# Shift and scale of the first norm summed on TensorE in four column groups, from weights loaded by rows

## The chip, the cores and the metric

The kernel runs on one core of a Trainium2 chip. The metric is the device time of one execution in microseconds (us). Five engines work from their own instruction queues and meet in semaphores: PE (TensorE; PEld is its weight load), DVE (VectorE), ACT (ScalarE), POOL (GpSimd) and SP (SyncE, which here only issues DMAs). A wait in a queue holds everything behind it on that queue.

## What is computed

One block of an encoder, 256 tokens of width 1024, float32:

```python
mod = c @ w_ada + b_ada                      # 1024 -> 6144
sh1, sc1, g1, sh2, sc2, g2 = split(mod, 6)   # 1024 each
h = rms_norm(x, norm_mix_g) * (1 + sc1) + sh1
proj = h @ w_in                              # 3080 columns: cb, cc, cu, z, xbc, dt_raw (8)
y_a = cb * causal_dwconv(cc * cu)            # short convolution branch
y_b = ssd(z, silu(causal_dwconv(xbc)), softplus(dt_raw + bias), ...)   # state space branch
x = x + g1 * (concat(y_a, y_b) @ w_out)
h = rms_norm(x, norm_ffn_g) * (1 + sc2) + sh2
x = x + g2 * moe_ffn(h, ...)                 # router, one shared expert, top 8 of 64 experts
out = rms_norm(x)
```

## The kernel before

Weights pass through a ring of slots in SBUF. Four of them serve the stage before the experts. `LOADS` lists its loads in order, each as (what, piece, slot); SP goes through the list, and at each entry waits until the slot's last user is done, so that one wait holds all later loads. The user is given as a count on a semaphore: `ada_acc` counts pieces of w_ada used up, `proj_mm` counts projections done, `mix_ps` quarters of the out-projection.

The conditioning `mod` is made in eight pieces of 768 columns. w_ada's 1024 rows lie eight to a partition. For each piece DVE adds up `MOD += ccol[k] * w[k]` for k = 0 to 7 (line 871, `ada(j)`), which leaves 128 partial sums a column. The sum over the partitions is made on PE: for the first norm 16 matmuls, each with 128 columns of `MOD` as the stationary operand and one column of ones (line 1296), give shift and scale with channels as partitions; for the other four vectors `mod_rows(r)` (line 1405) multiplies 512 columns of `MOD` by a matrix of ones, which gives the row on all partitions, and ACT copies it back (line 735). The bias is put into row 0 of `MOD` by ACT (lines 664, 665).

The first two pieces are loaded in halves, the third in two parts (`FIRST` = 512 columns first). The order of the queue is w_ada 0, x, w_ada 1, the first part of w_ada 2, the late part of w_in's last piece, the rest of w_ada 2, the rest of that w_in piece, and so on by `LOADS`.

With shift and scale at hand, DVE forms h (transposed by PE, line 1287) in eight instructions (line 895). The time step `dt_raw` is then made with the eight heads as rows and the tokens as columns: w_in's eight columns stationary, 256 tokens moving (line 1305), copied by ACT (line 693) and transposed back by PE behind the first projection (line 1312). DVE goes on with softplus and the decay.

24 projections of 128 channels follow on PE (line 1325) in `ORDER`, with the smaller matmuls of the state space branch put behind certain ones: after the 16th and 17th `cs_rows` (line 1351; the first waits for dt·x, line 956), after the 18th `c_dot_b`, after the 20th `y_heads`, after the 22nd `y_squares` (line 1376, waits for DVE's line 1004). Then `mod_rows` 0 to 5, and the out-projection (line 1441) in four quarters (t, h), with the transposes of the second norm's h2 for t = 0 (line 1416) before the last. The first quarter waits in four steps for DVE's convolution branches (lines 1017 to 1023).

DVE's program runs: the step, `ada(2)` rest and `ada(3)`, three convolutions, `ada(4)`, three convolutions, two more, `ada(5)`, dt·x, decay rows, C·B, the weighted scores (line 992), `ada(6)`, the skip product (line 999), gate and squares (lines 1003, 1004), the branch's norm, four short-convolution branches, `ada(7)`, then the residual (lines 1032, 1034) and the second norm (lines 1039 to 1049).

The router and a sort of the experts by load follow. SP reads the sorted order from memory (line 511) and streams the experts' 3 MiB each through five slots; only expert 0 is loaded before the sort.

## Time and profile before

| | us |
|---|---|
| median of 3 runs (lowest, highest) | 706.77 (706.59, 708.68) |
| profiled execution | 708.67 |
| its span, first to last instruction | 706.9 |
| PE busy | 642.9 (91%) |
| DVE busy | 293.1 (41%) |
| ACT busy | 130.7 (18%) |
| mean DMA rate | 355 GB/s |

The page gives busy time by engine over the span; a timeline gives for each merged group of instructions its start, its length, what it does as output<-inputs with shapes, and in brackets how long the engine was idle before it and what released it. Matmul instructions in float32 come in twos. "PEclk" in a window is the granted TensorE clock as a share of full speed.

### The profile page before, as it was taken

How to read it: one execution, taken by the hardware profiler on the slowest of the kernel's cores; microseconds unless marked ns; L12 is line 12 of the kernel's file. 1: busy time of each engine (PE TensorE's matmuls, PEld its weight loads, DVE VectorE, ACT ScalarE, POOL GpSimd, SP SyncE). 2: the span in 40 equal slices, each digit the busy share in tenths (PEclk: the TensorE clock that was granted, in tenths of full speed). 3: DMA queues.
4: the chain of work that ended last, by engine and by line, in shares of the span. 5: the costliest groups of instructions: out<-in, count | busy, mean ns of one | idle time of the engine just before them, and what ended most of it. 6: DMA issues, size and time to landing. Idle time of an engine off the chain costs nothing.

```text
span 706.9 us, 11349 instructions
## 1 busy us (share of the span) xinstructions
PE 642.9 (91%) x4206; PEld 374.9 (53%) x4206; DVE 293.1 (41%) x775; ACT 130.7 (18%) x278; POOL 43.4 (6%) x223
## 2 busy tenths in 40 slices
PE   0469999999998899999999999999999999997882
PEld 0448886854544555556545565455554555553440
DVE  4649996778274233231332313323233232331115
ACT  3501123031320111111111111111111111111112
POOL 7000000000201000000000000000000000000000
PEclk9999999999999999999999999999999999999997
DMA  7998699724029999999999999999999999999951
GB/s 232 395 386 313 246 353 373 292 108 178 1 86 424 420 421 421 419 421 420 420 421 418 423 420 420 422 420 422 420 419 420 420 420 420 421 420 420 420 228 61
DMA packets 46010, 250.72 MB, mean 355 GB/s; under 512 B 4673, under 2 KB 7809, under 8 KB 20993
## 3 DMA queue, kind: packets, MB, share of 16 engines
q1 hardware_dynamic: 44434, 248.59, 86.6%
q10 hardware_dynamic: 1520, 1.39, 0.6%
q8 instruction: 35, 0.57, 0.3%
q14 instruction: 21, 0.17, 0.1%
HBM read 248.91 MB, written 1.05 MB: 354 GB/s over the span
## 4 chain that ended last, share of the span: by engine, by line
PE 67%; DVE 17%; DMA 12%; issue 1%; ACT 1%; ACTq 1%; SPq 0%; DVEq 0%
PE PS L1529 10%; PE PS L1525 9%; PE PS L1535 9%; PE PS L1508 8%; DVE MOD L871 7%; DMA ring<-in_we_up_dram 7%; PE PS L1583 5%; DMA ring<-in_w_ada_dram 5%; PE PS L1561 5%; PE PS L1557 5%; PE PS L1566 4%; PE PS L1579 2%; PE PS L1544 2%; PE PS L1325 1%; PE PS L1471 1%
## 5 line engine op out<-in xcount | busy, mean ns | idle before, releaser
L1167 DVE SCALAR_TENSOR_TENSOR arena<-arena,gate,PS 128x128 f32<-128x128 f32 (+1 forms) x48 | 17.9, 373 | 176.6 <-ACT arena L786 176.6
L1529 PE MATMUL PS<-ring,arena 128*64 128x256 f32 x736 | 88.4, 391 | 0.0
L1325 PE MATMUL PS<-hT,ring 128*128 128x256 f32 x384 | 84.8, 380 | 0.0
L1325 PEld LDWEIGHTS PS<-hT,ring 128*128 128x128 f32 x384 | 72.5, 190 | 11.1 <-issue 1.6
L1178 DVE TENSOR_TENSOR YLO<-PS,YHI 128x512 fp32r<-128x512 f32 x57 | 39.4, 691 | 93.3 <-ACT YHI L797 93.3
L871 DVE SCALAR_TENSOR_TENSOR MOD<-ring,ccol,MOD 128x768 f32<-128x768 f32 (+2 forms) x72 | 66.9, 930 | 13.1 <-ACT MOD L664 6.7
L1535 PE MATMUL PS<-ring,arena 128*32 128x256 f32 x1024 | 64.4, 403 | 7.5 <-DMA ring<-in_we_up_dram 7.5
L1508 PE MATMUL PS<-G,H2HI 128*128 128x256 f32 (+1 forms) x256 | 69.5, 307 | 1.3 <-ACT arena L777 0.7
L1525 PE MATMUL PS<-ring,arena 128*128 128x512 f32 x144 | 66.4, 612 | 0.6 <-issue 0.6
L1529 PEld LDWEIGHTS PS<-ring,arena 128*64 128x64 f32 x736 | 49.6, 134 | 31.7 <-issue 2.1
L797 ACT CAST YHI<-PS 128x512 fp32r<-128x512 f32 x57 | 33.5, 587 | 169.3 <-PE PS L1561 79.7
L1508 PE MATMUL PS<-G,H2LO 128*128 128x256 f32 (+1 forms) x256 | 62.1, 278 | 0.0
L1508 PEld LDWEIGHTS PS<-G,H2HI 128*128 128x128 f32 x256 | 48.5, 190 | 14.6 <-issue 10.4
L1535 PEld LDWEIGHTS PS<-ring,arena 128*32 128x32 f32 x1024 | 33.0, 112 | 38.1 <-issue 16.8
L786 ACT ACTIVATE arena<-PS 128x128 f32<-128x128 f32 (+1 forms) x48 | 14.3, 299 | 203.5 <-PE PS L1529 75.2
L1159 DVE COPY arena<-PS 128x512 f32<-128x512 f32 (+1 forms) x32 | 20.3, 633 | 75.1 <-PE PS L1508 75.1
L1508 PEld LDWEIGHTS PS<-G,H2LO 128*128 128x128 f32 x256 | 48.7, 190 | 2.7 <-issue 2.3
L1525 PEld LDWEIGHTS PS<-ring,arena 128*128 128x128 f32 x144 | 26.8, 191 | 33.7 <-issue 33.7
L1561 PE MATMUL PS<-ring,arena 128*64 128x512 f32 x184 | 44.6, 605 | 0.0
L1583 PE MATMUL PS<-YHI,SCAT 64*128 64x512 f32 x156 | 34.8, 443 | 2.6 <-DVE YLO L1178 2.6
L1557 PE MATMUL PS<-ring,arena 128*128 128x512 f32 x72 | 35.6, 617 | 1.4 <-DVE YLO L1178 1.3
L630 POOL COPY rcur<-rankm 128x2 f32 x63 | 12.5, 199 | 366.4 <-PE PS L1487 332.6
(255 smaller groups left out, 623.5 us busy)
## 6 DMA issues: line engine op xcount, KB each, us to landing
ring<-in_we_gate_dram SPq DMA_DIRECT2D x64, 1024.0 KB, 18.1
ring<-in_we_up_dram SPq DMA_DIRECT2D x64, 1024.0 KB, 20.7
ring<-in_we_down_dram SPq DMA_DIRECT2D x64, 1024.0 KB, 19.3
ring<-in_w_ada_dram SPq DMA_DIRECT2D x5, 3072.0 KB, 11.4
ring<-in_w_in_dram SPq DMA_DIRECT2D x3, 3072.0 KB, 18.0
ring<-in_w_ada_dram SPq DMA_DIRECT2D x4, 1536.0 KB, 15.8
ring<-in_w_out_dram SPq DMA_DIRECT2D x1, 3072.0 KB, 18.7
ring<-in_w_ada_dram SPq DMA_DIRECT2D x1, 2048.0 KB, 26.0
```

The lines of the kernel that those rows point to most:

```text
L797: act.copy(y_part(YHI, p, h), bank(5)).then_inc(yhi_ready, 1)
L871: ins = dve.scalar_tensor_tensor(out=dst, in0=w[:, k, c0:c1], scalar=ccol[:, k:k + 1], in1=dst, op0=ALU.mult, op1=ALU.add)
L1178: dve.tensor_tensor(y_part(YLO, p, h), bank(5), y_part(YHI, p, h).bitcast(F32), ALU.subtract).then_inc(ylo_ready, 1)
L1325: mm = pe.matmul(PS[:, 2 + q % QB, 0:TOK], w[:, k, (m % 6) * P:(m % 6) * P + P], hT[:, k, :], start=(k == 0), stop=(k == KD - 1))
L1508: m = pe.matmul(PS[:, xt_bank(n), 256 * half:256 * half + w], h2[:, t, k * P:(k + 1) * P], G[:, i % 2, t, 0:w], start=(t == 0 and part_no ...
L1525: m = pe.matmul(bank(6).rearrange("p (a c n) -> p a c n", a=2, c=FT), xt[:, k, :], gu_cols(w[0], k), start=(k == 0), stop=(k == KD - 1))
L1529: m = pe.matmul(PS[64 * c:64 * c + 64, 6, 0:FE].rearrange("p (a n) -> p a n", a=2), xt[:, k, :], gu_cols(w[0], k, c), start=(k == 0), stop ...
L1535: m = pe.matmul(PS[32 * g:32 * g + 32, 6, 0:FE].rearrange("p (a n) -> p a n", a=2), xt[:, k, 32 * sub:32 * sub + 32], gu_cols(w[sub], k, c ...
L1557: m = pe.matmul(bank(5), HTT[:, p % 2, cc * P:(cc + 1) * P], w[0][:, cc, 512 * half:512 * half + 512], start=(cc == 0), stop=(cc == FT - 1))
L1561: m = pe.matmul(PS[64 * c:64 * c + 64, 5, :], HTT[:, p % 2, 64 * cc:64 * cc + 64], w[0][:, cc, 512 * c:512 * c + 512], start=(cc == 0), st ...
L1566: m = pe.matmul(PS[32 * g:32 * g + 32, 5, :], HTT[:, p % 2, 64 * cc + 32 * sub:64 * cc + 32 * sub + 32], w[sub][:, cc, 512 * c:512 * c + 5 ...
L1583: m = pe.matmul(bank(2 * t + c), SCAT[64 * c:64 * c + 64, p % 2, t * P:(t + 1) * P], y[64 * c:64 * c + 64, 0:512], start=False, stop=True, ...
```

## The change

- `LOADS`: w_ada now comes in nine pieces, three for each third (2048 columns) of the matrix: the k rows 0 to 2, 3 to 5 and 6 to 7 of every partition. w_in's piece 2 goes ahead of w_ada 3; the last piece, 8, is appended. The halves and the split third piece are gone.
- Shift and scale of the first norm: PE multiplies the rows of pieces 0 to 2 itself (`ada_rows`): ccol's column k broadcast to 32 columns is stationary, 512 columns of weights move, for four column groups g of 32 PSUM partitions. The bias comes by four broadcast DMAs on ACT's queue, DVE adds it (`mod1`), and four matmuls against every 32nd column of the identity turn the rows into columns.
- The other two thirds stay with DVE, as six pieces of two or three products of 2048 columns. Their places in DVE's program are those of the old pieces 2/3, 4, 5, 6, 7.
- The time step is formed with tokens as rows: hT stationary, eight columns of w_in moving; copy and transposes are gone.
- `mod_rows` 4 and 5 move from before the out-projection to behind its first quarter. A row of a third waits for all pieces of that third.

```diff
 A, I, O, S = "ada", "in", "out", "shared"
-LOADS = [(A, 0, 0), (A, 1, 1), (A, 2, 2), (I, 3, 3), (A, 3, 1), (I, 2, 0), (A, 4, 2), (I, 1, 1), (A, 5, 2),
-         (I, 0, 3), (A, 6, 2), (O, 0, 0), (S, 0, 1), (A, 7, 2), (O, 1, 3)]
-FIRST_SLOT = 2
+LOADS = [(A, 0, 0), (A, 1, 1), (A, 2, 2), (I, 3, 3), (I, 2, 0), (A, 3, 1), (A, 4, 2), (I, 1, 1), (A, 5, 2),
+         (I, 0, 3), (A, 6, 2), (O, 0, 0), (S, 0, 1), (A, 7, 2), (O, 1, 3), (A, 8, 2)]
+ADA_COLS = 2 * D
+ADA_K = [(0, 3), (3, 6), (6, 8)]
 OUT_K = [(0, 6), (6, 8)]
 OUT_ORDER = [4, 5, 6, 7, 2, 3, 0, 1]
 ORDER = [21, 22, 23, 18, 19, 20, 16, 17, 12, 13, 14, 15, 8, 9, 10, 11, 6, 7, 4, 5, 2, 3, 0, 1]
-FIRST = 2 * D - 2 * PIECE
 CONVS = [5, 6, 7, 2, 3, 4, 0, 1]
 LATE = 384
 NQ = len(ORDER)
...
         def ada_w(n):
-            return ring[:, slot_of(n), 0:KD * PIECE].rearrange("p (k n) -> p k n", k=KD)
+            k0, k1 = ADA_K[LOADS[n][1] % 3]
+            return ring[:, slot_of(n), 0:(k1 - k0) * ADA_COLS].rearrange("p (k n) -> p k n", n=ADA_COLS)
         def load_no(what, j):
             return [load[:2] for load in LOADS].index((what, j))
...
             sp.dma_start(ccol[:], c[0].rearrange("(p k) -> p k", p=P)).then_inc(ccol_in, 16)
-            sp.dma_start(brow, b_ada[0:1, :]).then_inc(bada_in, 16)
-            user = {3: (bias_in_mod, 2)}
-            nada = nin = 0
+            user = {}
+            nin = 0
             for n, (what, j, s) in enumerate(LOADS):
                 if s in user:
                     sp.wait_ge(*user[s])
                 if what == A:
-                    nada += 1
-                    user[s] = (ada_acc, nada)
-                    src = w_ada[0, :, PIECE * j:PIECE * j + PIECE].rearrange("(p k) n -> p k n", p=P)
-                    if j < 2:
-                        sp.dma_start(ada_w(n)[:, 0:KD // 2, :], src[:, 0:KD // 2, :]).then_inc(ada_half[j], 16)
-                        sp.dma_start(ada_w(n)[:, KD // 2:KD, :], src[:, KD // 2:KD, :]).then_inc(loaded[s], 16)
-                    elif j == 2:
-                        sp.dma_start(ada_w(n)[:, :, 0:FIRST], src[:, :, 0:FIRST]).then_inc(ada2_first, 16)
-                    else:
-                        sp.dma_start(ada_w(n), src).then_inc(loaded[s], 16)
+                    user[s] = (ada_used, j + 1) if j < 3 else (ada_acc, j - 2)
+                    c0, (k0, k1) = ADA_COLS * (j // 3), ADA_K[j % 3]
+                    sp.dma_start(ada_w(n), w_ada[0, :, c0:c0 + ADA_COLS].rearrange("(p k) n -> p k n", p=P)[:, k0:k1, :]
+                                 ).then_inc(loaded[s], 16)
                     if j == 0:
                         sp.dma_start(X[:], x[0].rearrange("(t p) d -> p t d", p=P)).then_inc(x_in, 16)
...
                     src = w_in[0, :, PIECE * j:PIECE * j + w].rearrange("(k p) n -> p k n", p=P)
                     if j == 3:
                         sp.dma_start(dst[:, :, LATE:w], src[:, :, LATE:w]).then_inc(in3_late, 16)
-                        n2 = load_no(A, 2)
-                        sp.dma_start(ada_w(n2)[:, :, FIRST:PIECE],
-                                     w_ada[0, :, PIECE * 2 + FIRST:PIECE * 3].rearrange("(p k) n -> p k n", p=P)
-                                     ).then_inc(loaded[slot_of(n2)], 16)
                         sp.dma_start(dst[:, :, 0:LATE], src[:, :, 0:LATE]).then_inc(loaded[s], 16)
                     else:
...
                               allow_slow_non_contiguous=True).then_inc(small_in, 16)
             act.dma_start(rbias[:], router_bias[0].partition_broadcast(P)).then_inc(small_in, 16)
+            for g in range(4):
+                act.dma_start(bias1[32 * g:32 * g + 32, :],
+                              b_ada[0, 512 * g:512 * g + 512].partition_broadcast(32)).then_inc(bias1_in, 16)
             act.nop().then_inc(small_issued, 1)
-
-            act.wait_ge(bada_in, 16)
-            act.wait_ge(mod_zero, 2)
-            act.copy(MOD[0:1, 0:2 * D], brow[:, 0:2 * D]).then_inc(bias_in_mod, 1)
-            act.copy(MOD[0:1, 2 * D:6 * D], brow[:, 2 * D:6 * D]).then_inc(bias_in_mod, 1)
+            act.wait_ge(mod_zero, 1)
+            act.dma_start(MOD[0:1, 2 * D:6 * D], b_ada[0:1, 2 * D:6 * D]).then_inc(bada_in, 16)
...
                 dve.wait_ge(s, signal(ins, s))
-            dve.memset(MOD[:, 0:2 * D], 0.0).then_inc(mod_zero, 1)
-            def ada(j, first_columns=False):
+            def ada(j):
                 n = load_no(A, j)
                 w = ada_w(n)
-                c0, c1 = 0, PIECE
-                if j < 2:
-                    dve.wait_ge(ada_half[j], 16)
-                elif first_columns:
-                    dve.wait_ge(ada2_first, 16)
-                    c1 = FIRST
-                else:
-                    dve.wait_ge(loaded[slot_of(n)], loaded_count(n))
-                    if j == 2:
-                        c0 = FIRST
-                dst = MOD[:, PIECE * j + c0:PIECE * j + c1]
-                for k in range(KD):
-                    if j < 2 and k == KD // 2:
-                        dve.wait_ge(loaded[slot_of(n)], loaded_count(n))
-                    ins = dve.scalar_tensor_tensor(out=dst, in0=w[:, k, c0:c1], scalar=ccol[:, k:k + 1], in1=dst,
+                k0, k1 = ADA_K[j % 3]
+                dve.wait_ge(loaded[slot_of(n)], loaded_count(n))
+                dst = MOD[:, ADA_COLS * (j // 3):ADA_COLS * (j // 3) + ADA_COLS]
+                for k in range(k0, k1):
+                    ins = dve.scalar_tensor_tensor(out=dst, in0=w[:, k - k0, :], scalar=ccol[:, k:k + 1], in1=dst,
                                                    op0=ALU.mult, op1=ALU.add)
-                    done = ada2_used if first_columns else ada_acc
-                    link(ins, done if k == KD - 1 else None)
-
-            dve.wait_ge(ccol_in, 16)
-            dve.wait_ge(bias_in_mod, 1)
-            ada(0)
+                    link(ins, ada_acc if k == k1 - 1 else None)
             dve.wait_ge(ss_ready, TT)
             link(dve.tensor_scalar(small[:, 2:4], small[:, 0:2], 1.0 / D, EPS, ALU.mult, ALU.add), ms_ready)
             dve.wait_ge(std_ready, 1)
             link(dve.reciprocal(small[:, 6:8], small[:, 4:6]), rstd_ready)
             dve.wait_ge(small_in, 16 * 5)
-            ada(1)
-            ada(2, first_columns=True)
+            dve.wait_ge(bias1_in, 16 * 4)
+            dve.wait_ge(ada_used, 3)
+            dve.tensor_tensor(mod1, bank(1), bias1, ALU.add).then_inc(mod1_ready, 1)
...
                                                   in1=XC[:, b, :], op0=ALU.mult, op1=ALU.add),
                          conv_ready if k == SK - 1 else None)
-            dve.wait_ge(bias_in_mod, 2)
-            ada(2)
+            dve.wait_ge(ccol_in, 16)
+            dve.wait_ge(bada_in, 16)
             ada(3)
+            ada(4)
             for b in CONVS[0:3]:
                 conv(b)
-            ada(4)
+            ada(5)
             for b in CONVS[3:6]:
                 conv(b)
...
             link(dve.tensor_tensor(csv[:, 3 * NH:4 * NH], csv[:, 2 * NH:3 * NH], csv[:, 0:NH], ALU.subtract), cs_ready)
             for b in CONVS[6:8]:
                 conv(b)
-            ada(5)
+            ada(6)
             dve.wait_ge(xsT_ps, 1)
...
                     signal(dve.tensor_tensor(e, e, CBT[:, v, g, :].unsqueeze(1).to_broadcast([P, HPG, P]),
                                              ALU.mult), wts_ready)
-            ada(6)
+            ada(7)
             dve.wait_ge(y_ps, 1)
...
                                                   in1=YC[:, b, :], op0=ALU.mult, op1=ALU.add))
                 signal(dve.tensor_tensor(YC[:, b, :], YC[:, b, :], CB[:, b, :], ALU.mult), ya_ready)
-            ada(7)
+            ada(8)
             dve.wait_ge(modrow_ready, 2)
...
             pe.transpose(PS[:, 7, 0:R_END], prm, ident[0:R_END, 0:R_END]).then_inc(prm_ps, 1)
+
+            def ada_rows(part_no):
+
+                n = load_no(A, part_no)
+                k0, k1 = ADA_K[part_no]
+                pe.wait_ge(loaded[slot_of(n)], loaded_count(n))
+                for k in range(k0, k1):
+                    for g in range(4):
+                        m = pe.matmul(PS[32 * g:32 * g + 32, 1, :], ccol[:, k:k + 1].to_broadcast([P, 32]),
+                                      ada_w(n)[:, k - k0, 512 * g:512 * g + 512], start=(k == 0), stop=(k == KD - 1))
+                m.then_inc(ada_used, 1)
+
+            pe.wait_ge(ccol_in, 16)
+            ada_rows(0)
+            ada_rows(1)
             pe.wait_ge(xn_ready, TT)
             for k in range(KD):
                 for t in range(TT):
                     m = pe.transpose(PS[:, 2 + k // 2, (k % 2) * TOK + t * P:(k % 2) * TOK + t * P + P],
                                      XN[:, t, k * P:(k + 1) * P], ident[:])
             m.then_inc(xnT_ps, 1)
-
-            for j in range(2 * KD):
-                if j * P < 2 * PIECE:
-                    pe.wait_ge(ada_acc, j * P // PIECE + 1)
-                else:
-                    pe.wait_ge(ada2_used, 1)
-                m = pe.matmul(PS[:, 0, j:j + 1], MOD[:, j * P:(j + 1) * P], ones[:, 0:1], start=True, stop=True)
+            ada_rows(2)
+
+            pe.wait_ge(mod1_ready, 1)
+            for q in range(4):
+                m = pe.matmul(PS[:, 0, q:2 * KD:4], mod1[:, q * P:(q + 1) * P], ident[:, 0:P:32], start=True, stop=True)
             m.then_inc(modcol_ps, 1)
             n3 = load_no(I, 3)
             pe.wait_ge(in3_late, 16)
+            pe.wait_ge(col_ready, 1)
             w3 = ring[:, slot_of(n3), 0:KD * LASTP].rearrange("p (k n) -> p k n", k=KD)
-            for k in range(KD):
-                pe.wait_ge(h1_ready, k + 1)
-                m = pe.matmul(PS[0:NH, 7, 128:128 + TOK], w3[:, k, PIECE:PIECE + NH], hT[:, k, :],
-                              start=(k == 0), stop=(k == KD - 1))
-            m.then_inc(dtrow_ps, 1)
-
-            def dt_transposes():
-                pe.wait_ge(dtrow_ready, 1)
-                for t in range(TT):
-                    m = pe.transpose(PS[:, 7, t * NH:(t + 1) * NH], DTROW[:, t * P:(t + 1) * P], ident[0:NH, 0:NH])
-                m.then_inc(dt_ps, 1)
+            for t in range(TT):
+                for k in range(KD):
+                    if t == 0:
+                        pe.wait_ge(h1_ready, k + 1)
+                    m = pe.matmul(PS[:, 7, t * NH:(t + 1) * NH], hT[:, k, t * P:(t + 1) * P],
+                                  w3[:, k, PIECE:PIECE + NH], start=(k == 0), stop=(k == KD - 1))
+            m.then_inc(dt_ps, 1)
             def project(q):
...
             def mod_rows(r):
                 c0 = 2 * D + 512 * r
-                pe.wait_ge(ada_acc, (c0 + 512 + PIECE - 1) // PIECE)
+                pe.wait_ge(ada_acc, 3 * (r // 4 + 1))
                 if r >= 2:
                     pe.wait_ge(modrow_ready, r - 1)
                 dst = bank(r % 2 if r < 6 else 2 + r % 2)
                 pe.matmul(dst, ones[:], MOD[:, c0:c0 + 512], start=True, stop=True).then_inc(modrow_ps, 1)
             pe.wait_ge(y_used, CBLK)
-            for r in range(6):
+            for r in range(4):
                 mod_rows(r)
...
                                       w[:, k - OUT_K[j][0], 512 * h:512 * h + 512],
                                       start=(place == 0), stop=(place == KD - 1))
                     m.then_inc(mix_ps, 1)
+                    if (t, h) == (0, 0):
+                        for r in range(4, 6):
+                            mod_rows(r)
                     if (t, h) == (1, 0):
                         h2_transposes(0)
```

Left out are the declarations of semaphores and tiles and the removal of the calls named above.

## Rows read from the trace of the kernel before

**Rows 1.** Busy time by engine, clock and DMA of one 100 us window of the expert stage.

```profile
...
500.00:600.00 100.00, 99.96 (x742) 54.59 (x735) 27.98 (x95) 16.05 (x40) 6.24 (x32) 1.00 1.01 420
...
```

**Rows 2.** Timeline, SyncE's DMA issues: start us, us, what (whole front stage).

```profile
...
106.14 0.66 SPq L503 DMA_DIRECT2D ring<-in_w_out_dram  x1
...
118.40 0.43 SPq L462 DMA_DIRECT2D ring<-in_ws_down_dram  x1
...
206.86 0.36 SPq L458 DMA_DIRECT2D ring<-in_we_gate_dram  x1
...
```

**Rows 3.** Timeline of PE: start us, us, what, idle before and its releaser.

```profile
...
26.11 3.67 PE L1287 MATMUL PS<-ident,arena 128*128 128x128 f32 x16 [13.90 <-ACT arena L676]
...
40.16 1.87 PE L1296 MATMUL PS<-ones,MOD 128*128 128x1 f32 x8 [4.46 <-DVE MOD L871]
43.09 5.99 PE L1305 MATMUL PS<-hT,ring 128*8 128x256 f32 x16 [1.06 <-DVE hT L895]
...
106.90 1.98 PE L1351 MATMUL PS<-MOD,ones 128*128 128x512 f32 x4 [0.41 <-DVE arena L956]
...
113.89 3.62 PE L1325 MATMUL PS<-hT,ring 128*128 128x256 f32 x16
...
137.70 1.99 PE L1376 MATMUL PS<-arena,ones 128*128 128x256 f32 x8 [0.82 <-DVE arena L1004]
...
146.44 5.61 PE L1405 MATMUL PS<-MOD,ones 128*128 128x512 f32 x12
151.89 20.84 PE L1441 MATMUL PS<-ring,arena 128*128 128x512 f32 x48
174.38 1.06 PE L1416 MATMUL PS<-ident,arena 128*128 128x128 f32 x8 [1.66 <-DVE arena L1049]
175.28 7.03 PE L1441 MATMUL PS<-ring,arena 128*128 128x512 f32 x16
...
```

**Rows 4.** Timeline of DVE, the same columns.

```profile
...
33.84 6.27 DVE L871 SCALAR_TENSOR_TENSOR MOD<-ring,ccol,MOD 128x512 f32<-128x512 f32 x8 [0.92 <-DMA ring<-in_w_ada_dram]
...
52.99 0.17 DVE L901 TENSOR_TENSOR dtv<-PS,hrow 128x16 f32<-128x16 f32 x1 [7.78 <-PE PS L1312]
...
125.04 8.40 DVE L871 SCALAR_TENSOR_TENSOR MOD<-ring,ccol,MOD 128x768 f32<-128x768 f32 x8
133.47 1.66 DVE L999 SCALAR_TENSOR_TENSOR arena<-arena,dskip,PS 128x256 f32<-128x256 f32 x4
...
157.73 8.39 DVE L871 SCALAR_TENSOR_TENSOR MOD<-ring,ccol,MOD 128x768 f32<-128x768 f32 x8
...
```

**Rows 5.** Chain that ended last, expert stage: start us, us, what.

```profile
...
263.60 1.85 PE PS L1566 x16
...
287.44 3.76 PE PS L1535 x64
...
```

**Rows 6.** Groups of DVE instructions by shape, 53 to 158 us: mean ns.

```profile
...
L871 DVE SCALAR_TENSOR_TENSOR MOD<-ring,ccol,MOD 128x768 f32<-128x768 f32 x33 | 33.6, 1019 | 1.7 <-DMA ring<-in_w_ada_dram 0.6
...
L871 DVE SCALAR_TENSOR_TENSOR MOD<-ring,ccol,MOD 128x256 f32<-128x256 f32 x8 | 3.9, 485 | 0.3
...
```

**Rows 7.** Busy time by engine, clock and DMA, 30 to 32 us.

```profile
...
30.00:32.00 2.00, 2.00 (x10) 2.00 (x10) 1.93 (x3) 1.98 (x5) 0.00 (x0) 1.00 1.05 384
...
```

**Rows 8.** DMA of the first 60 us.

```profile
...
DMA packets 10045, 20.69 MB, mean 345 GB/s; under 512 B 1377, under 2 KB 4513, under 8 KB 10041
...
```

**Rows 9.** DMA issues of the whole span: what, how many, KB, us to landing.

```profile
...
ring<-in_ws_down_dram SPq DMA_DIRECT2D x1, 1024.0 KB, 13.8
ring<-in_w_out_dram SPq DMA_DIRECT2D x1, 1024.0 KB, 4.9
...
```

**Rows 10.** DMA issues from 166 to 168 us (expert 0), the same columns.

```profile
...
ring<-in_we_down_dram SPq DMA_DIRECT2D x1, 1024.0 KB, 8.8
...
```

**Rows 11.** Busy time, clock and DMA around a wait of PE near the end.

```profile
...
642.00:643.00 1.00, 0.66 (x8) 0.46 (x12) 0.00 (x0) 0.00 (x0) 0.00 (x0) 0.50 1.03 426
...
```

**Rows 12.** Timeline of PE, the same place.

```profile
...
642.34 5.19 PE L1535 MATMUL PS<-ring,arena 128*32 128x256 f32 x64 [4.54 <-DMA ring<-in_we_up_dram]
...
```

## Prediction before the run

> **What bounds the kernel now.** I read the windows of the whole span first. From 210 us on the DMA engines are full: a window of 100 us late in the run has a DMA share of 1.01 and 420 GB/s, and TensorE is busy for 99.96 of the 100 us as well [rows 1]. The experts are streamed as fast as memory gives them, so this stage has a fixed length, and it begins when the sorted order of the experts is known: the first load that needs it is issued at 206.86 us, and the span ends 500.0 us later [rows 2]. What the change does before 207 us is therefore passed on one to one, and what it does must be read there.
>
> The timelines of PE and DVE tell what sets the 207 us. The first TensorE stage ends in a run of projections; DVE forms the row products of the conditioning (`ada`) between its other work, in program order, and both engines are nearly full. In the rows of PE between 100 and 175 us the gaps are short: 0.41 us before the decay rows, 0.82 before the squares, 1.66 before the transposes of h2, each released by DVE [rows 3]. The out-projection ends at 175.28 + 7.03 = 182.3 us [rows 3], and all that follows (second norm, router, sort) hangs on it, 24.6 us up to the first load in order. The change has to be followed up to the end of that out-projection.
>
> **The front.** Before, the last piece for the first norm landed at 33.8 us, then came 8 DVE products (6.27 us) [rows 4] and 8 PE instructions from 40.16 to 42.0 [rows 3]: 8.3 us from landing to the columns. Now PE multiplies the rows itself. Sixteen instructions of 512 columns in four column groups take 1.85 us at full clock in the expert stage [rows 5]; a third of the matrix (three row blocks) is 24 instructions, 2.8 us, or twice that at half clock, and the last third is 16, 1.9 or 3.7. Then one DVE addition of 512 columns from PSUM (0.7 us, between the 256 and 768 column products [rows 6]) and eight PE instructions as before. With the last piece landing at the same time: 1.9 + 0.8 + 1.0 = 3.7 us at full clock, 3.7 + 0.8 + 1.9 = 6.4 at half, against 8.3. The bias, now four broadcasts of 64 KB on ACT's queue, delays the second load's issue by about as many issues (1.5 to 2.5 us), which the megabytes ahead of it in the queue cover.
>
> But PE is in program order. The piece before it landed about 2.1 MB at 384 GB/s earlier [rows 7], near 28.3 us. Now its 24 instructions stand ahead of the 16 transposes of x, which took 3.67 us from 26.11 [rows 3]. At half clock: 28.3 + 5.6 + 3.7 = 37.6, then 3.7 + 0.8 + 1.9 = 44.0, two us later than 42.0. At full clock from about 32: near 38.5.
>
> The time step: 16 instructions of 256 columns took 5.99 us, then DVE's first use of the result came at 52.99, 7.78 us idle before it [rows 3, 4]. Now 32 instructions, each with its own 128-column weight load. The nearest rows are the column matmuls: 8 in 1.87 us [rows 3], 0.23 each. I take that one for half clock and the transposes' 8 in 1.06 us (0.13 each, at 174.38) for full: 4.2 to 7.5 us, about 5 in the likely case, where the level changes on the way: the copy, the transposes and the wait behind the first projection go, and DVE gets the time step some 6 us earlier. The first projection starts between 44 us (full clock) and 51.5 (half).
>
> The clock. The column of the granted clock reads 1.00 in the front [rows 7], but the durations say otherwise: 16 instructions of 256 columns take 5.99 us from 43.09 and 3.62 from 113.89, 16 transposes 3.67 us from 26.11 where 8 take 1.06 later [rows 3]. I read the lower of the two levels (1.2 and 2.4 GHz) from 26 us until into the time step. The 3.67 us of transposes had not raised it: the column matmuls at 40.16 still take 0.23 us each. The time step in its old form served as the warm-up; eight-column matmuls are as thin as the column matmuls. I give the projections a cold start of 2.3 us of loss in the likely case. Before, the first of them started at 49.1 (43.09 + 5.99). With this loss they stand between 4.9 us earlier and 4.9 later; the likely case is 1 to 2 earlier.
>
> The Trainium skill, page "TensorE: Matmul & The Clock Gate", Part 4, says that transposes do not count as activity for the clock. The trace agrees for the first 16 [rows 3]; by that rule a clock gained in the row products is more easily lost again, and the dearer front (third rival) gets more weight.
>
> **The middle.** Now the conditioning comes in pieces of 2048 columns. A product of 256 columns takes 485 ns, one of 768 takes 1019 [rows 6]: 1.04 ns a column, so 2.35 for 2048, 2.38 with its link; the two ends are a 2048-column tensor_tensor's 2.29 and 2.45. Sixteen instructions are 38 us where 48 were 46: DVE does 8 us less. It cannot use it, since pieces come late: up to the end of `ada`(4)'s load 22.5 MiB must move (14 of w_ada, 1 of x, 6 of w_in, 1.5 of router, gains and bias), 23.6 MB, and 20.69 MB have by 60 us now [rows 8]; the rest at 400 GB/s gives 67.2. Products to 74.4; then 5 MiB (w_in and `ada` 5, whose issue waits for products, from about 69 us) to 82, products to 86.8; w_in and `ada` 6, 6 MiB, to 97.2, under which the convolutions hide; products to 104.4, then 1.3 for dt·x: 105.7. PE takes it at 106.90 now, having waited 0.41 [rows 3]. So PE's gain up to here is at most 1.2 us however early the front is, and a front that is 1 us early does as well as one that is 4.9 early. I take -1.2 in the likely case.
>
> **Where it turns: the load of `ada`(7).** The list of loads keeps its order, but the pieces' numbers move up by one. After the weighted scores DVE runs `ada`(7), not `ada`(6), at 125.04 [rows 4]. Its load stands in SP's queue behind the shared expert, which waits for the 18th projection; that ends at 113.89 + 3.62 = 117.5, and the last of the three shared loads is issued at 118.40 [rows 2, 3]. Now the out-projection's load stands ahead of it, and it lands at 118.40 + 13.8 = 132.2 [rows 9]; that load was issued at 106.14 [rows 2]; now it is issued when the 12th projection is done (49 + 12 x 3.5, about 92 us) and gone by then, so the shared expert takes expert 0's 8.8 us [rows 10]: 127.2. Then 3.15 MB of `ada`(7) at 421 GB/s are 7.5 us: 134.7. DVE, ready at 125.0, waits 9.7 us. Behind it in DVE's order stand the skip product, the gate and the squares, and PE's `y_squares` waits for these, with the last two projections behind it. Products 7.1 us, 141.8 against 133.47 [rows 4]: +8.3. PE stands from 136.9 to 146.0.
>
> **And again: `ada`(8).** Rows 4 and 5 of the modulation now need the last piece, and PE's `mod_rows(4)` stands in the middle of the out-projection. Before, the four first convolution branches end as `ada`(7) begins, 157.8 us, and the first quarter of the out-projection ends at 151.89 + 6.95 = 158.8 [rows 3, 4]. With +8.3: 166.1 and 167.0. The load (2 MiB, behind w_out's 4.9 us [rows 9]) is there by 165, hidden. But two products of 2.38 end at 170.9, two rows on PE cost 1.9 (12 instructions 5.61 [rows 3]), and only then come two quarters (13.9), the transposes (1.1) and the last quarter (6.9): 194.7. Against 182.3: +12.4, of which 4.1 belong here. The 1.9 us taken from before the out-projection gain nothing, as it is then waiting for DVE's branches. The 1.66 us that PE waited for h2 [rows 3] are used up in this.
>
> **The clock in the new holes.** After 4.54 us without work PE ran 64 instructions in 5.19 us [rows 12], with 0.50 granted at its start [rows 11], that otherwise take 3.76 [rows 5]: 1.4 us. The first hole is 9 us and surely costs, and the work behind it is on the path: 1.4 to 3, I take 2. The second is 3.9 us; half of that, 1.
>
> The Trainium skill, the same page, "HAM oscillation — how this bites in real kernels", holds that a PE waiting on transfers between bursts starts each burst at the lower clock. The one hole agrees [rows 11, 12]. By the rule both holes would cost, 2 + 2, and the sum would be one higher.
>
> **The sum.** -1.2 + 8.3 + 4.1 + 3.0 = +14.2 us. The profiled execution took 708.67 (span 706.9), 1.9 above the median of 706.77, so the sum is put on the median: 721.0.
>
> **Rivals.**
> *The pieces come in time for `ada`(7)*: transfers overlap more than I count. Then there is no 8.3, the 0.82 wait before the squares goes: -1.2 - 0.8 + 4.1 + 1 = +3.1, 709.9. Against it speaks that SP issues in order and S is only issued at 117.5; the load would have to land within 7.5 us of that, with 6 MiB to move. 0.06.
> *The loads keep up everywhere* (the other side): the pieces of the middle are there too, the front's whole 4.9 comes through, and with it 0.4 and 0.8 of waits and 0.2 of transposes: -6.3 + 4.1 = -2.2, 704.6. It decides from the point where `ada`(4) is loaded by 62 us and `ada`(7) by 125. 420 GB/s is the most any window shows; 0.04.
> *A cold front*: half clock through row products, transposes and time step, first projection at 51.5 and cold: +4.2 instead of -1.2 at the 18th projection, 726.4. For it speaks that thin work did not raise the clock; against it, two dense bursts of up to 5.6 us. 0.18.
>
> **How the numbers follow.** Likely case 0.68, its own range 716 to 724 (clock losses 0 to 5, front -2 to 0, A7's landing ±1). With the cold front up to 727: 716 to 727.5 leaves out the two cheap rivals and 0.06 for what I have not seen. A measurement of this kernel can tell about 0.3%, 2.1 us, from no change: faster 0.04, same 0.03 (704.6 and 709.9 lie at its edges), slower 0.93.
>
> **What would show it.** DVE idle 9 to 10 us before the 2048-column products that follow the weighted scores, released by the DMA of w_ada; PE idle about as long before the squares, then slow. The load of `ada`(7) issued right after the shared expert's. PE idle near 4 us inside the out-projection, before the row matmuls, released by DVE. The first ordered expert load near 221 us, and a stage of 500 us behind it. The columns of the first norm near 38 to 44. Wrong would be: no DMA wait at the seventh piece; or a front later than 46, which I would find in the time of the first projection.

## The result

The changed kernel takes 725.76 us (median of 4 runs, 722.8 to 728.86), the kernel before 707.72 (4 runs, 706.59 to 709.05): 1.0255 times as long, 95% interval 1.0206 to 1.0303. That is 18.0 us slower. The profiled execution took 725.65 us, its span is 723.9.

SP's issues and PE in the span after, from the timelines (start us, us, what, idle before and its releaser); they answer to [rows 2, 3]:

```profile
...
117.59 0.43 SPq L460 DMA_DIRECT2D ring<-in_ws_down_dram  x1
118.06 0.72 SPq L471 DMA_DIRECT2D ring<-in_w_ada_dram  x1
158.36 0.38 SPq L490 DMA_DIRECT2D ring<-in_w_out_dram  x1
...
225.21 0.36 SPq L456 DMA_DIRECT2D ring<-in_we_gate_dram  x1
...
```

```profile
...
23.76 5.35 PE L1263 MATMUL PS<-ring,ccol 128*32 128x512 f32 x24 [6.56 <-DMA ring<-in_w_ada_dram]
29.04 2.24 PE L1273 MATMUL PS<-ident,arena 128*128 128x128 f32 x16
...
34.04 1.06 PE L1280 MATMUL PS<-ident,arena 128*128 128x4 f32 x8 [0.91 <-DVE arena L856]
36.10 6.70 PE L1292 MATMUL PS<-ring,hT 128*128 128x8 f32 x32 [1.00 <-DVE hT L865]
42.65 22.96 PE L1306 MATMUL PS<-hT,ring 128*128 128x256 f32 x96
...
```

```profile
...
96.67 1.09 PE L1322 MATMUL PS<-ident,arena 128*128 128x128 f32 x8 [2.76 <-ACT arena L687]
97.60 8.76 PE L1306 MATMUL PS<-hT,ring 128*128 128x256 f32 x32
106.19 1.88 PE L1332 MATMUL PS<-MOD,ones 128*128 128x512 f32 x4
...
146.44 3.78 PE L1357 MATMUL PS<-arena,ones 128*128 128x256 f32 x8 [10.37 <-DVE arena L975]
150.02 8.31 PE L1306 MATMUL PS<-hT,ring 128*128 128x256 f32 x32
...
163.41 7.31 PE L1420 MATMUL PS<-ring,arena 128*128 128x512 f32 x16 [1.49 <-DMA ring<-in_w_out_dram]
174.25 3.78 PE L1384 MATMUL PS<-MOD,ones 128*128 128x512 f32 x4 [3.53 <-DVE MOD L845]
177.82 14.90 PE L1420 MATMUL PS<-ring,arena 128*128 128x512 f32 x32
...
193.67 7.03 PE L1420 MATMUL PS<-ring,arena 128*128 128x512 f32 x16
...
```

The first load in order is issued at 225.21 us, 18.35 later than before, and 498.7 us remain where it was 500.0 [rows 2]: the expert stage passes the delay on, but for 1.3 us by which it is shorter in this profile. The out-projection ends at 193.67 + 7.03 = 200.7 against 182.3 [rows 3], the same 18.4.

The front is much earlier. The column matmuls, at 40.16 before, stand at 34.04, and the first projection, at 49.1 before, at 42.65. At 106.19 little of this is left (106.90 before). It was held once on the way, 2.76 us at 96.67, and ran the 32 instructions behind that in 8.76 us; 32 of these otherwise take 7.07. From there PE loses the time in three places: 10.37 us idle before the squares, 1.49 for w_out's second part, 3.53 for the modulation rows in the out-projection. And the instructions right behind the holes are slow: the squares 3.78 us (1.99 before), the last two projections 8.31 (7.07 elsewhere), two modulation rows 3.78 (1.88 at 106.19), two quarters of the out-projection 14.9 (13.9).

DVE's side, from its timeline, answers to [rows 4]:

```profile
...
35.13 0.17 DVE L860 SCALAR_TENSOR_TENSOR AB<-PS,COL 128x8 f32<-128x8 f32 x1 [1.15 <-PE PS L1280]
...
42.83 0.17 DVE L871 TENSOR_TENSOR dtv<-PS,hrow 128x16 f32<-128x16 f32 x1 [4.62 <-PE PS L1292]
...
58.54 7.13 DVE L845 SCALAR_TENSOR_TENSOR MOD<-ring,ccol,MOD 128x2048 f32<-128x2048 f32 x3 [9.25 <-DMA ring<-in_w_ada_dram]
...
97.47 7.13 DVE L845 SCALAR_TENSOR_TENSOR MOD<-ring,ccol,MOD 128x2048 f32<-128x2048 f32 x3 [1.40 <-DMA ring<-in_w_ada_dram]
...
135.05 7.13 DVE L845 SCALAR_TENSOR_TENSOR MOD<-ring,ccol,MOD 128x2048 f32<-128x2048 f32 x3 [10.74 <-DMA ring<-in_w_ada_dram]
142.22 1.66 DVE L970 SCALAR_TENSOR_TENSOR arena<-arena,dskip,PS 128x256 f32<-128x256 f32 x4
...
169.46 4.73 DVE L845 SCALAR_TENSOR_TENSOR MOD<-ring,ccol,MOD 128x2048 f32<-128x2048 f32 x2
...
```

Every 2048-column piece but the last waited for its load: 9.25, 1.40 and 10.74 us in the rows shown, 0.25 and 2.26 us for the other two. Three products take 7.13, two 4.74.

The clock of the same places, from windows (after "PEclk" come the DMA share and GB/s):

```profile
...
30.00:34.00 4.00, 3.13 (x28) 1.45 (x26) 0.69 (x1) 2.67 (x5) 0.00 (x0) 1.00 1.06 378
34.00:38.00 4.00, 2.96 (x19) 2.90 (x19) 2.79 (x10) 0.88 (x2) 0.00 (x0) 0.81 1.05 391
38.00:42.00 4.00, 4.00 (x20) 4.00 (x21) 0.21 (x1) 0.00 (x0) 0.00 (x0) 0.50 1.04 392
98.00:100.00 2.00, 2.00 (x6) 1.53 (x6) 1.97 (x2) 0.00 (x0) 0.00 (x0) 0.50 1.01 403
...
146.00:150.00 4.00, 3.56 (x8) 2.86 (x9) 0.39 (x1) 0.00 (x0) 0.00 (x0) 0.50 0.00 0
174.00:178.00 4.00, 3.75 (x5) 1.69 (x6) 1.57 (x3) 0.58 (x1) 0.00 (x0) 0.50 0.71 227
...
```

### The profile page after: what moved, and what is told of

The parts are those of the page before. It is cut to its first block, busy times and chain, and to the rows that moved or that the text cites. A ratio compares the mean times of both kernels' runs of the same rounds, so it can differ in the third digit from the quotient of the medians.

```text
span 723.9 us, 11397 instructions
## 1 busy us (share of the span) xinstructions
PE 655.8 (91%) x4260; PEld 379.8 (52%) x4260; DVE 262.6 (36%) x719; ACT 124.9 (17%) x275; POOL 43.3 (6%) x223
## 4 chain that ended last, share of the span: by engine, by line
PE 69%; DMA 17%; DVE 10%; ACT 1%; issue 1%; ACTq 1%; SPq 1%; DVEq 0%
PE PS L1511 10%; DMA ring<-in_w_ada_dram 10%; PE PS L1507 9%; PE PS L1490 8%; PE PS L1517 8%; DMA ring<-in_we_up_dram 7%; PE PS L1565 5%; PE PS L1543 5%; PE PS L1539 5%; PE PS L1548 4%; DVE MOD L845 3%; PE PS L1420 3%; PE PS L1306 3%; PE PS L1561 2%; PE PS L1526 2%; DVE arena L904 1%
## 5 line engine op out<-in xcount | busy, mean ns | idle before, releaser
L1306 PE MATMUL PS<-hT,ring 128*128 128x256 f32 x384 | 89.4, 395 | 0.0
L1306 PEld LDWEIGHTS PS<-hT,ring 128*128 128x128 f32 x384 | 76.2, 200 | 12.3 <-issue 1.1
L845 DVE SCALAR_TENSOR_TENSOR MOD<-ring,ccol,MOD 128x2048 f32<-128x2048 f32 x16 | 37.6, 2351 | 24.3 <-DMA ring<-in_w_ada_dram 23.9
```

The source lines that it names most:

```text
L845: ins = dve.scalar_tensor_tensor(out=dst, in0=w[:, k - k0, :], scalar=ccol[:, k:k + 1], in1=dst, op0=ALU.mult, op1=ALU.add)
L1306: mm = pe.matmul(PS[:, 2 + q % QB, 0:TOK], w[:, k, (m % 6) * P:(m % 6) * P + P], hT[:, k, :], start=(k == 0), stop=(k == KD - 1))
```

## The experiments

Nine kernels ran beside the two. "Before" stands beside them with a median of 707.2 to 707.8 us in the same sessions. Sums use 725.8 for the changed kernel.

**1. Piece 7 ahead of the shared expert** (`a7_first`)

```diff
-         (I, 0, 3), (A, 6, 2), (O, 0, 0), (S, 0, 1), (A, 7, 2), (O, 1, 3), (A, 8, 2)]
+         (I, 0, 3), (A, 6, 2), (O, 0, 0), (A, 7, 2), (S, 0, 1), (O, 1, 3), (A, 8, 2)]
```

> The changed kernel with one entry of the load list moved: w_ada's piece 7 stands ahead of the shared expert instead of behind it. My theory (piece 7 is late only because its issue waits in SP's order behind the shared expert's wait for the 18th projection): the load is issued when piece 6 is used up, near 104.6 us, and lands near 115; DVE's 10.7 us wait and PE's 10.4 us wait before the squares go, the half-clock stretch behind them too (3.0 us), and the 22nd projection's place keeps no gap: about 725.8 - 8.7 - 3.0 - 0.8 = 713.3 us, range 712 to 715. Rival (the transfer itself or the large products are slow, wherever the load stands): over 720 us, with a DMA wait of several us left before the products of piece 7. Second rival (something else, as the gate in the out-projection, would take over the whole time): no change, 725.

Measured: 713.5 us (6 runs), 1.0072 (1.0049 to 1.0095) times before, so 12.3 us come back by moving one entry. PE runs the squares without a wait and in 1.89 us, and pays in the out-projection as the changed kernel does:

```profile
...
137.88 1.89 PE L1357 MATMUL PS<-arena,ones 128*128 128x256 f32 x8
139.61 7.07 PE L1306 MATMUL PS<-hT,ring 128*128 128x256 f32 x32
...
162.58 3.78 PE L1384 MATMUL PS<-MOD,ones 128*128 128x512 f32 x4 [3.53 <-DVE MOD L845]
166.16 14.92 PE L1420 MATMUL PS<-ring,arena 128*128 128x512 f32 x32
...
```

So the 12.3 us do not come from a slow transfer or from DVE's large products: the place of the load in the queue costs them.

**2. Rows 4 and 5 one quarter later** (`rows45_late`)

```diff
-                    if (t, h) == (0, 0):
+                    if (t, h) == (0, 1):
                         for r in range(4, 6):
                             mod_rows(r)
```

> The changed kernel with modulation rows 4 and 5 formed on PE after the second quarter of the out-projection instead of after the first; the load list stays as it is. My theory (the place in PE's order costs the wait for piece 8's products, 3.5 us, plus a stretch at the lower clock, 2.9 us): the end of the out-projection moves from 200.7 to about 194.4 us of the span, time about 719.5 us, range 718 to 721. Rival (the end hangs on DVE's work after the branches, and the clock stretch would come anyway): 724 or more.

Measured: 720.42 us (4 runs), 1.0178 (1.0152 to 1.0204). 5.3 us come back between the medians; in the two profiles the first load in order is 7.0 us earlier, 218.20 against 225.21. About 1 us of the 7.0 has nothing to do with the move: behind the first hole, ahead of these rows, this profile's last two projections took 7.34 us and not 8.31. The rows now take 1.88 us and PE waits for nothing there:

```profile
...
163.25 14.12 PE L1420 MATMUL PS<-ring,arena 128*128 128x512 f32 x32 [1.55 <-DMA ring<-in_w_out_dram]
177.21 1.88 PE L1384 MATMUL PS<-MOD,ones 128*128 128x512 f32 x4
...
```

**3. Both moves** (`both_moved`: the edits of 1 and 2)

> Both moves together on the changed kernel: piece 7 ahead of the shared expert, rows 4 and 5 after the second quarter. If the two costs are separate and add up, about 725.8 - 12.5 - 6.3 = 707 us, range 705.5 to 709, that is the time of the kernel before. Rival (they share a part, since each delay hides the other): 710 or more. A time well under 704 would say that the front part had been worth more than I read in the profile.

Measured: 706.78 us (10 runs), 0.9991 (0.9977 to 1.0006). The two costs add up to near the whole: 12.3 + 5.3 = 17.6, and 19.0 measured, where the changed kernel's own four times lie 6 us apart. Without them the change is worth nothing that a measurement can tell.

**4. The hole filled** (`warm_hole`)

```diff
             def y_squares():
+                pe.wait_ge(proj_evac, 20)
+                for i in range(WARM):
+                    pe.matmul(bank(6), ones[:], XC[:, 0:2, :], start=True, stop=True)
                 pe.wait_ge(sq_ready, 1)
```

> The changed kernel with eleven extra matmuls of 512 columns (about 9.5 us, their result is not used) put on PE into its 10.4 us wait before the squares; nothing else changes. My theory (the hole lets the clock fall to the lower level, and the squares and the two projections behind it pay 3.0 us: 3.78 against 1.99 and 8.31 against 7.07): the squares take 2.0 us and both projections 7.1, the time falls to about 722.8 us, range 721.5 to 724. Rival (the slow squares come from PSUM or SBUF traffic of DVE and not from the clock): the squares stay near 3.8 us and the time near 725.8 or above.

`WARM` is 11. The result of these matmuls is not used. Measured: 723.2 us (4 runs), 1.0207 (1.0178 to 1.0236). PE's timeline, and the clock in the hole:

```profile
...
136.29 9.61 PE L1358 MATMUL PS<-arena,ones 128*128 128x512 f32 x22
146.88 1.99 PE L1361 MATMUL PS<-arena,ones 128*128 128x256 f32 x8 [0.98 <-DVE arena L976]
148.71 7.07 PE L1307 MATMUL PS<-hT,ring 128*128 128x256 f32 x32
...
```

```profile
...
142.00:146.00 4.00, 3.90 (x10) 1.40 (x8) 3.90 (x7) 0.00 (x0) 0.00 (x0) 1.00 0.00 0
...
```

The squares start at about the same time (146.88 against 146.44) and take 1.99 us, the projections 7.07, once the hole is filled; the granted clock in it is 1.00. DVE worked on as it had. The lower clock behind this hole was 1.8 + 1.2 = 3.0 us of the delay in the changed kernel's profile; between the medians it is 2.6.

**5. The old kernel with its list in that order** (`before_late6`)

```diff
-         (I, 0, 3), (A, 6, 2), (O, 0, 0), (S, 0, 1), (A, 7, 2), (O, 1, 3)]
+         (I, 0, 3), (O, 0, 0), (S, 0, 1), (A, 6, 2), (A, 7, 2), (O, 1, 3)]
```

> The kernel before the change, with one entry of its load list moved: w_ada's piece 6 stands behind the shared expert, where the change leaves the piece that DVE wants at this point. Nothing of the new row products, column groups or time step is in it. My theory (the order of the list alone makes the hole): the piece lands near 134.7 us instead of 117, its eight products end near 143.1 instead of 133.5, PE waits about 10 us before the squares and then runs them at half clock: 707.7 + 9.6 + 3.0 = 720.3 us, range 718.5 to 722. Rival (the old kernel has slack there that the new one has lost): under 714.

Measured: 721.37 us (4 runs), 1.0186 (1.0164 to 1.0208). The old kernel gets the same hole, with none of the new matmuls in it:

```profile
...
149.59 3.78 PE L1376 MATMUL PS<-arena,ones 128*128 128x256 f32 x8 [12.31 <-DVE arena L1004]
...
```

```profile
...
136.93 8.40 DVE L871 SCALAR_TENSOR_TENSOR MOD<-ring,ccol,MOD 128x768 f32<-128x768 f32 x8 [11.41 <-DMA ring<-in_w_ada_dram]
...
```

**6. The old kernel with the new time step** (`before_dt_rows`: the edit of the time step alone, as in the change)

> The kernel before the change with the time step alone formed in the new way (tokens as rows, eight columns moving, no copy and no transposes). My theory (the 32 thin matmuls take 6.7 us against 5.99, do not raise the clock as the old 16 do, and the first projections pay 2.3 us at the lower level; DVE gets its result 3 us earlier and has no use for it): PE's stream stands 2.8 us later, 0.4 of it is taken up by the wait before the decay rows: 707.7 + 2.4 = 710.1 us, range 708.8 to 711.5. Rival (the earlier time step on DVE is what counts, or PE's stream is not the bound there): 707.7 or less.

Measured: 710.06 us (10 runs), 1.0033 (1.0022 to 1.0044), 2.3 us slower. The 32 matmuls take 6.97 us at a granted clock of 0.50. The first six projections, 96 instructions, take 22.7 us; before, 16 took 3.72 and the next 80 took 17.53, 21.2 together:

```profile
...
25.84 3.57 PE L1285 MATMUL PS<-ident,arena 128*128 128x128 f32 x16 [13.63 <-ACT arena L676]
29.25 1.40 PE L1294 MATMUL PS<-ones,MOD 128*128 128x1 f32 x12
...
42.70 6.97 PE L1306 MATMUL PS<-ring,hT 128*128 128x8 f32 x32 [1.06 <-DVE hT L893]
49.52 22.71 PE L1320 MATMUL PS<-hT,ring 128*128 128x256 f32 x96
...
```

```profile
...
46.00:50.00 4.00, 4.00 (x19) 4.00 (x19) 0.26 (x2) 0.00 (x0) 0.00 (x0) 0.50 1.03 401
...
```

Its first rows show something else. Twelve column matmuls right behind the 16 transposes took 1.40 us, 0.12 each; in the kernel before, eight took 1.87, 0.23 each [rows 3]. In this profile, then, PE was at its higher level by the end of 3.57 us of transposes, with 13.63 us of idle time before them.

**7. The second half put in order** (`tail_moved`)

```diff
-         (I, 0, 3), (A, 6, 2), (O, 0, 0), (S, 0, 1), (A, 7, 2), (O, 1, 3), (A, 8, 2)]
+         (I, 0, 3), (A, 6, 2), (O, 0, 0), (A, 7, 2), (S, 0, 1), (A, 8, 2), (O, 1, 3)]
...
+            ada(8)
             dve.wait_ge(ystd_ready, 1)
...
-            ada(8)
             dve.wait_ge(modrow_ready, 2)
...
-            for r in range(4):
+            for r in range(6):
                 mod_rows(r)
```

and the two rows taken out of the out-projection.

> The changed kernel with its second half put in order and its first half left: piece 7 ahead of the shared expert, piece 8 ahead of w_out's second part, piece 8's products on DVE in its wait for the square root before the branch's norm (5.2 us idle there before), and modulation rows 0 to 5 all ahead of the out-projection as they were. My theory (then nothing of the conditioning gates the out-projection; what is left is the front's gain of 0.7 us, the 0.8 us wait before the squares and 0.4 behind the branches): 707.7 - 1.9 = 705.8 us, range 704.5 to 707. Rival (piece 8 lands too late for that place, or delays the branch's norm): 707.5 or more.

Measured: 704.84 us (8 runs), 0.9960 (0.9946 to 0.9973). What is left of the front's gain is lost in the middle:

```profile
...
65.98 27.87 PE L1306 MATMUL PS<-hT,ring 128*128 128x256 f32 x128
97.04 1.33 PE L1322 MATMUL PS<-ident,arena 128*128 128x128 f32 x8 [3.19 <-ACT arena L687]
98.17 8.55 PE L1306 MATMUL PS<-hT,ring 128*128 128x256 f32 x32
...
```

PE waits 3.19 us for the transposes of xs (ACT is behind DVE's convolutions there), and the next two projections take 8.55 us, 1.5 more than at full clock.

**8. All loads in the order of need** (`all_loads_moved`: as 7, and the list's first half too; the diff is against the change's list with run 7's order of the second half)

```diff
-LOADS = [(A, 0, 0), (A, 1, 1), (A, 2, 2), (I, 3, 3), (I, 2, 0), (A, 3, 1), (A, 4, 2), (I, 1, 1), (A, 5, 2),
-         (I, 0, 3), (A, 6, 2), (O, 0, 0), (A, 7, 2), (S, 0, 1), (A, 8, 2), (O, 1, 3)]
+LOADS = [(A, 0, 0), (A, 1, 1), (A, 2, 2), (I, 3, 3), (A, 3, 1), (A, 4, 2), (I, 2, 0), (A, 5, 2), (I, 1, 1),
+         (A, 6, 2), (I, 0, 3), (O, 0, 0), (A, 7, 2), (S, 0, 1), (A, 8, 2), (O, 1, 3)]
```

> As the run with the second half in order, and the first half of the load list in the order of need too: w_ada 3 and 4 ahead of w_in's piece 2, w_ada 5 ahead of w_in's piece 1, w_ada 6 ahead of w_in's piece 0. My theory (the front of the change is worth 4.8 us at the sixth projection, and only pieces that come late on DVE take it back before the transposes of xs and the decay rows): PE's 2.8 us wait before the transposes of xs and the 1.7 us at half clock behind it go, the decay rows start near 101.5 us instead of 106.2: 705.8 - 4.4 = 701.4 us, range 699.5 to 704. Rival (w_in's piece 2 now comes late for the seventh projection, or the middle is bound by DVE's work and not by its loads): 705 or more.

Measured: 699.61 us (5 runs), 0.9885 (0.9867 to 0.9904), 8.2 us faster than before and 26 faster than the change as it stands, with the same work. The wait and the slow stretch are gone:

```profile
...
42.64 22.89 PE L1306 MATMUL PS<-hT,ring 128*128 128x256 f32 x96
...
93.66 1.04 PE L1322 MATMUL PS<-ident,arena 128*128 128x128 f32 x8
94.53 7.07 PE L1306 MATMUL PS<-hT,ring 128*128 128x256 f32 x32
101.44 1.88 PE L1332 MATMUL PS<-MOD,ones 128*128 128x512 f32 x4
...
```

**9. The same with the old time step** (`all_loads_old_dt`)

> The run with all loads in the order of need, with the time step formed in the old way again (heads as rows, 256 tokens moving, copy by ACT, two transposes behind the first projection). My theory (the new time step costs 6.8 us and leaves the first projections about 2.3 us at the lower clock; the old one is 6 us or less and dense): PE's sixth projection ends 2 to 4 us earlier than at 65.4, DVE's step ends about 3 us later, which its idle time ahead of w_ada's piece 3 takes up; time 699.6 - 2.3 = 697.3 us, range 695.5 to 698.8. Rival (with the middle now full, DVE's later time step delays pieces 3 and 4 and so the decay rows): 699.6 or more.

Measured: 701.02 us (6 runs), 0.9908 (0.9893 to 0.9923), 1.4 us slower than run 8: the time went the rival's way, but not by the rival's mechanism.

```profile
...
35.44 3.61 PE L1295 MATMUL PS<-hT,ring 128*8 128x256 f32 x16 [1.00 <-DVE hT L870]
...
42.85 17.53 PE L1315 MATMUL PS<-hT,ring 128*128 128x256 f32 x80
...
65.74 6.61 PE L1315 MATMUL PS<-hT,ring 128*128 128x256 f32 x16 [4.79 <-DMA ring<-in_w_in_dram]
...
```

The old time step takes 3.61 us here and the clock stays up; the sixth projection ends at 42.85 + 17.53 = 60.4, 5.1 us earlier than in run 8 (42.64 + 22.89 = 65.5) and not 2 to 4. Then PE waits 4.79 us for w_in's piece 2, which run 8's list brings later than the change's, and runs the 16 instructions behind the wait in 6.61 us, 3.0 more than at full clock (3.62). So the 5.1 us are more than lost again: the transposes of xs start at 96.36, in run 8 at 93.66. DVE starts pieces 3 and 4 at the same time in both runs (50.6 and 58.0), so the rival's late time step held nothing up there. The mechanism that I named was there; the gain ran into a load. A list that brings that piece in time for this kernel was not run.

## Why the prediction was right, and where its terms were off

The direction, the two places and their causes came out as said. In the prediction's own terms, measured at the starts and ends in the profile:

| term | forecast | measured |
|---|---|---|
| shift at the decay rows | -1.2 | -0.7 |
| late `ada`(7), from there to the squares | +8.3 | +9.4 |
| lower clock behind that hole | +2.0 | +3.0 |
| `ada`(8) and rows 4, 5 in the out-projection | +4.1 | +3.8 |
| lower clock behind that hole | +1.0 | +2.9 |
| sum | +14.2 | +18.4 |

The time itself was forecast at 721.0 and measured at 725.8. Besides the 4.2 us of the sum, 0.95 us lie in the time of the kernel before, whose median of four runs is 707.72 and not the 706.77 that the sum was put on.

**The front.** Faster than the likely case: the columns are at DVE at 35.13 us, forecast 38 to 44, since the pieces landed earlier (PE waits until 23.76 for the second, for which I had 28.3) and the clock rose during the transposes: 0.68 from 29 to 30 us, 1.00 behind it, and the 16 transposes take 2.24 us. From 12 to 16 us the transfers ran at 410 GB/s, before the change at 225; whether the longer rows of the pieces do that or the order of the issues is not tried apart. The cold-front rival fell. Its argument, that transposes had not raised the clock before, held for the one trace that I had read: in run 6 they did. The time step took 6.7 us (forecast 4.2 to 7.5, about 5), and nearly all of it ran at the lower clock. The fall itself can't be put down to it: it came at 36.5 us, 0.4 us into the time step, and in the profiles of runs 1 to 4 between 35.1 and 35.3, in the 1.00 us of idle time ahead of it. What runs 6 and 8 show is that the 32 thin matmuls do not bring the clock back while PE is busy with them. The sixth projection ends 4.8 us earlier. The prediction's span for the first projection, 4.9 us either way "with this loss", does not follow from its own figures: 44 and 51.5 us with 2.3 us of loss, against 49.1, are 2.8 earlier and 4.7 later. That 4.8 came out is luck; only the rival of the other side used it.

**The middle.** The step was right that nearly nothing of it gets through, and its size near. Its reason was incomplete. dt·x ended at 104.63 + 1.29 = 105.9 (forecast 105.7), but PE was held before that, ahead of the transposes of xs: 2.76 us idle and then 1.7 at the lower clock. I had not looked there, as PE did not wait for them before. Run 8 shows that the order of the loads is behind it: it differs from run 7 in the list's first half alone, and 5.2 us come back. That DVE's place in its convolutions passes the wait on to ACT and PE is read from the profile, not tried by itself.

**`ada`(7).** Mechanism shown by runs 1 and 5, from both sides. The size was 1.1 us short: the shared expert's last part took 10.2 us from issue and not 8.8, and the piece landed 17.0 us after its issue at 118.06. The rival in which it comes in time fell.

**`ada`(8).** Shown by run 2. The load was there, the products and the place on PE cost 3.8. The 1.49 us for w_out's part cost nothing more, as PE then waits for DVE's branches.

**The clock.** The step that was mis-sized: 3.0 forecast, 5.9 measured. I gave the shorter hole half a chance to cost anything, 1 us; it cost 2.9, as much as the long one. Neither size is fixed: behind the long hole the loss was 3.0 us in this profile and 2.1 (3.78 and 7.34 for the same instructions) in run 2's, behind the short one 2.9 here and in run 1's profile and 1.8 (3.65 and 13.97) in run 4's. So the forecast of 2 for the long hole was as good as one profile can tell, and the 1 for the short hole was too low in all three. The two together are 2.9 of the 4.2 us by which the sum was short. The Trainium skill, "TensorE: Matmul & The Clock Gate", section "HAM oscillation — how this bites in real kernels", had both holes cost, and the trace agrees: 0.50 at 146 to 150 and at 174 to 178 us. By that rule the sum would have been 722 and not 721.

**The rival of the other side** (the loads keep up everywhere) is what run 8 makes of the change: 699.6, where the rival had 704.6. It left the 4.1 in; without it, it would have said 700.5. Its "420 GB/s is the most any window shows" was read too low, by the 426 of [rows 11] for one; nothing hangs on that.

## What to carry to other kernels

When pieces of work are cut anew, place each load by the point where it is used, not by its old position in the list: a queue that issues in order turns one entry behind an unrelated wait into the whole kernel's delay, and moving one entry gave back 12 us here. Ask of every saving on a path what arrives next; here a front 6 us earlier reached the end only after the loads of the middle were moved too. And price a new hole on TensorE at its length plus some 1.4 to 3 us lost to slow work behind it, whether it is 3 or 10 us long: that is what the profiles here show, and the same hole came out 1 us apart in two of them.

## What the runs showed of the hardware

A TensorE that is busy by the profile can stay at its lower clock: 32 matmuls of eight columns kept it busy for 4.00 of 4 us from 38 to 42 us, at a granted clock of 0.50, and run 6 shows the same for 6.97 us. In run 9, with 16 matmuls of 256 columns in their place, they took 3.61 us and the clock read 1.00 from 34 to 44 us; that is one profile, and whether the denser matmuls kept the clock up or it would not have fallen there anyway is not tried apart.

Idle stretches of 2.76 and 3.53 us were enough to lose the clock, and what the slow work behind a hole cost did not grow with the hole: 1.7 us behind 2.76, 1.8 to 2.9 behind 3.53, 1.4 behind 4.54 [rows 5, 12], 3.0 behind 4.79 (run 9), 3.0 and 2.1 behind 10.37 and 10.61, 2.3 behind 12.31 (run 5: 3.78 and 7.58).

Transposes run at either level: 16 took 3.67 us before the change [rows 3], 2.24 in the changed kernel, where the clock rose during them, and 1.97 in run 1, where it read 1.00 from 28.5 us. In run 6 they brought it up by themselves.

The column of the granted clock read 1.00 in the front of the kernel before although the durations there were those of the lower level [rows 3, 7]: where the two differ, the durations decided.
